# Routing tile by tile, and a first group picked in columns, in an encoder with a mixture of experts

## The diff under test

Each tile's choice (`choose`) and placing (`place`) runs by itself. The first tile's logits, choice and positions run during the output projection of the second tile, whose last chunk is done in halves (`out_last`). The second tile is added, transposed and put into columns in halves as well. The first quad is picked directly in columns: the product with `xs` as weights gives the transposed tokens, the first tile's part of it before the second tile is routed. The scaled tokens `xs` are written tile by tile before the choice. The gates, the weighted selection and the count for further rounds stand behind the first pick, in the first quad, and in every quad the transposes of `selw` stand behind the products with w1 and w3. The last ring slot is released by the second tile's logits, as before.

```diff
-KVB, WOB, OB, KSTB, RTB = (0, 2), ((0, 2), (4, 2)), (2, 0), (0, 1, 7, 6), (0, 4)
+NBANK = {0: (0, 2), 1: (4, 6), 2: (4, 6), 3: (0, 2), 4: (6, 4)}
+KVB, WOB, OB, KSTB = (0, 2), ((0, 2), (4, 2)), (2, 0), (0, 1, 7, 6)
+LGB, POSB, CNTB = (4, 6), (5, 7), 2
...
-                 5: (ring_used, 6), 0: (ring_used, PRE0), 6: (ring_used, PRE0), 9: (rt_mm[0], 1)}
+                 5: (ring_used, 6), 0: (ring_used, PRE0), 6: (ring_used, PRE0), 9: (rt_mm[0], 2)}
...
-                 5: (rt_mm[1], 1)}
+                 5: (rt_mm[1], 2)}
...
+                    if i in (2, 4) and a == 1 and k == 3:
+                        t.then_inc(n_trh[i // 2 - 1], 1)
...
+            def out_last(l):
+
+                for half in range(2):
+                    t = pe.matmul(ps[:, WOB[l][1] + half, :], mixTs[l][:, 5, P:2 * P],
+                                  wow[l][1][:, 1, 512 * half:512 * half + 512], start=False, stop=True)
+                    if half == 0:
+                        t.then_inc(wo_half[l], 1)
+                t.then_inc(ring_used, 2)
+
             def logits(l, a):
 
                 pe.wait_ge(s_small, SMALL)
-                pe.wait_ge(n_hT, TT * (2 * l + 2) + a + 1)
                 for k in range(KC):
-                    t = pe.matmul(ps[:, RTB[l], a * 64:a * 64 + NG + NE], hTs[l][:, k, a * P:(a + 1) * P], wlog[:, l, k, :],
+                    if a == 1 and k == 0:
+                        pe.wait_ge(n_half[l], 1)
+                    elif k == 0 or (a == 1 and k == 4):
+                        pe.wait_ge(n_hT, TT * (2 * l + 2) + a + 1)
+                    t = pe.matmul(ps[:, LGB[l], a * 64:a * 64 + NG + NE], hTs[l][:, k, a * P:(a + 1) * P], wlog[:, l, k, :],
                                   start=k == 0, stop=k == KC - 1)
+                t.then_inc(rt_mm[l], 1)
+
+            def positions0(l):
+
+                pe.wait_ge(rt_m[l], 1)
+                pe.matmul(ps[:, POSB[l], 0:NE], tri, msk[:, 0, :], start=True, stop=True).then_inc(rt_p[l], 1)
+
+            def positions1(l):
+
+                pe.wait_ge(rt_m[l], 2)
+                pe.matmul(ps[:, POSB[l], NE:2 * NE], ones, msk[:, 0, :], start=True, stop=False)
+                pe.matmul(ps[:, POSB[l], NE:2 * NE], tri, msk[:, 1, :], start=False, stop=True).then_inc(rt_p[l], 1)
+
+            def counts(l):
+
+                pe.matmul(ps[:, CNTB, 0:NE], ones, msk[:, 0, :], start=True, stop=False)
+                pe.matmul(ps[:, CNTB, 0:NE], ones, msk[:, 1, :], start=False, stop=True).then_inc(rt_p[l], 1)
+
+            def pick(a, ks):
+
+                for k in ks:
+                    t = pe.matmul(ps[:, k // 4, (k % 4) * P:(k % 4) * P + P], xs[:, a, k::KC],
+                                  sel[:, a].rearrange("p e s -> p (e s)"), start=a == 0 and k % 4 == 0,
+                                  stop=a == 1 and k % 4 == 3)
                 return t
 
             def route(l):
 
-                rb = RTB[l]
...
-            def quad(rn, l, c, pair, n0, sel_count, sliced=()):
+                i = 2 * l + 2
+                pe.wait_ge(sel_a0[l], 1)
+                pick(0, range(0, 4))
+                pe.wait_ge(res[l], 3)
+                transpose_tile(i, xres, 1, NBANK[i][1])
+                pick(0, range(4, 8))
+                logits(l, 1)
+                keep_warm(3, NBANK[i][1])
+                positions1(l)
...
-            def quad(rn, l, c, pair, n0, sel_count, sliced=()):
+            def quad(rn, l, c, pick_count, pair, n0, sel_count, sliced=()):
...
+                if pick_count is None:
+                    pick(1, range(KC)).then_inc(rn.sig.gathered, 1)
+                    counts(l)
+                else:
+                    for half in range(2):
+                        for a in range(TT):
+                            t = pe.matmul(ps[:, half, :], sel[:, a].rearrange("p e s -> p (e s)"),
+                                          xs[:, a, half * 512:half * 512 + 512], start=a == 0, stop=a == TT - 1)
+                        t.then_inc(rn.sig.picked, 1)
+                    pe.wait_ge(rn.sig.picked_sb, pick_count * 2 + 2)
+                    for k in range(KC):
+                        t = pe.transpose(ps[:, k // 4, (k % 4) * P:(k % 4) * P + P], xrow[:, k::KC], ident)
+                    t.then_inc(rn.sig.gathered, 1)
...
             out_proj(0, 1, (6,), 5)
             pe.wait_ge(at_oT, N1)
             out_proj(0, 0, (5,), 5).then_inc(ring_used, 2)
-            out_proj(0, 1, (7, 0, 1, 2), 5)
+            out_proj(0, 1, (7,), 5)
             pe.wait_ge(res[0], 1)
             transpose_tile(2, xres, 0, NBANK[2][0])
-            out_proj(0, 1, (3, 4), 5)
+            out_proj(0, 1, (0, 1), 5)
             logits(0, 0)
-            out_proj(0, 1, (5,), 5).then_inc(ring_used, 2)
-            keep_warm(1, RTB[0] + 1)
-            pe.wait_ge(res[0], 2)
-            transpose_tile(2, xres, 1, NBANK[2][1])
+            out_proj(0, 1, (2, 3), 5)
+            positions0(0)
+            out_proj(0, 1, (4,), 5)
+            out_last(0)
             route(0)
             experts(0)
...
             out_proj(1, 0, (0, 1, 2, 3, 4, 5), 5).then_inc(wo_mm, 1)
             pe.wait_ge(m_cp, 4)
-            out_proj(1, 1, (0, 1, 2), 5)
+            out_proj(1, 1, (0,), 5)
             pe.wait_ge(res[1], 1)
             transpose_tile(4, xres, 0, NBANK[4][0])
-            out_proj(1, 1, (3, 4), 5)
+            out_proj(1, 1, (1,), 5)
             logits(1, 0)
-            out_proj(1, 1, (5,), 5).then_inc(ring_used, 2)
-            keep_warm(1, RTB[1] + 1)
-            pe.wait_ge(res[1], 2)
-            transpose_tile(4, xres, 1, NBANK[4][1])
+            out_proj(1, 1, (2, 3), 5)
+            positions0(1)
+            out_proj(1, 1, (4,), 5)
+            out_last(1)
             route(1)
             experts(1)
...
+            def choose(l, a, rms):
+
+                vals, lgg, lge = lg[:, a, :], lg[:, a, 0:NG], lg[:, a, NG:NG + NE]
+                top_g, top1, top2, at = (sc[:, j, a:a + 1] for j in (0, 3, 4, 15))
+                dve.wait_ge(rt_mm[l], a + 1)
+                link(V.scalar_tensor_tensor(vals, ps[:, LGB[l], a * 64:a * 64 + NG + NE], rms, rbias[:, l, :],
+                                            ALU.mult, ALU.add))
+                link(V.tensor_reduce(top_g, lgg, AX_X, ALU.max))
+                link(V.scalar_tensor_tensor(gpen[:, a, :], lgg, top_g, iotam[:, 0:NG], ALU.is_equal, ALU.mult))
+                link(V.tensor_reduce(at, gpen[:, a, :], AX_X, ALU.min))
+                link(V.tensor_scalar(gpen[:, a, :], iotam[:, 0:NG], at, -BIG, ALU.not_equal, ALU.mult))
+                link(V.tensor_tensor(me[:, a, :].rearrange("p (g e) -> p g e", g=NG), lge.rearrange("p (g e) -> p g e", g=NG),
+                                     gpen[:, a, :].unsqueeze(2).to_broadcast([P, NG, EG]), ALU.add))
+                link(V.tensor_reduce(top1, me[:, a, :], AX_X, ALU.max))
+                link(V.scalar_tensor_tensor(t32a[:, a, :], me[:, a, :], top1, iotam[:, 0:NE], ALU.is_equal, ALU.mult))
+                link(V.tensor_reduce(at, t32a[:, a, :], AX_X, ALU.min))
+                link(V.tensor_scalar(oh1[:, a, :], iotam[:, 0:NE], at, None, ALU.is_equal))
+                link(V.scalar_tensor_tensor(t32b[:, a, :], oh1[:, a, :], -2 * BIG, me[:, a, :], ALU.mult, ALU.add))
+                link(V.tensor_reduce(top2, t32b[:, a, :], AX_X, ALU.max))
+                link(V.scalar_tensor_tensor(t32a[:, a, :], t32b[:, a, :], top2, iotam[:, 0:NE], ALU.is_equal, ALU.mult))
+                link(V.tensor_reduce(at, t32a[:, a, :], AX_X, ALU.min))
+                V.scalar_tensor_tensor(msk[:, a, :], iotam[:, 0:NE], at, oh1[:, a, :], ALU.is_equal, ALU.add).then_inc(rt_m[l], 1)
+
+            def place(l, a, done):
+
+                dve.wait_ge(rt_m[l], a + 1)
+                link(V.tensor_scalar(t32a[:, a, :], msk[:, a, :], -1000.0, 1000.0, ALU.mult, ALU.add))
+                dve.wait_ge(rt_p[l], a + 1)
+                link(V.tensor_tensor(ppos[:, a, 0:NE], t32a[:, a, :], ps[:, POSB[l], a * NE:(a + 1) * NE], ALU.add))
+                V.tensor_tensor(sel[:, a], iota.unsqueeze(1).to_broadcast([P, E4, CAP]),
+                                ppos[:, a, 0:E4].unsqueeze(2).to_broadcast([P, E4, CAP]), ALU.is_equal).then_inc(done, 1)
+
+            def add_and_route(l):
 
                 i = 2 * l + 2
-                for a in range(TT):
-                    if a == 0 and l == 0:
-                        dve.wait_ge(ring_used, PRE0 - 2)
-                    elif a == 0:
-                        dve.wait_ge(wo_mm, 1)
+                if l == 0:
+                    dve.wait_ge(ring_used, PRE0 - 2)
+                else:
+                    dve.wait_ge(wo_mm, 1)
+                V.tensor_tensor(xres[:, 0, :], xres[:, 0, :],
+                                ps[:, WOB[l][0]:WOB[l][0] + 2, :].rearrange("p b n -> p (b n)"), ALU.add).then_inc(res[l], 1)
+                dve.wait_ge(s_small, SMALL)
+                columns(i, 0, hTs[l])
```

(105 more changed lines are left out.)

41 lines of the change are left out of this document (6 added, 35 removed).

## What the kernel has to compute

```python
xt = rms_norm(x, norm_ffn[i]).reshape(-1, D)
g_prob = softmax(xt @ w_group + b_group)
g_gate, g_idx = top_k(g_prob, 1)
e_logits = (xt @ w_router + b_router).reshape(n_tok, 4, 8)
e_logits = take_along_axis(e_logits, g_idx[:, :, None], axis=1)[:, 0]
top_l, top_i = top_k(e_logits, 2)
gate = softmax(top_l) * g_gate
expert = g_idx * 8 + top_i
# each expert on its tokens, added up by the gates
y[tok] += gate * ((silu(xt[tok] @ w1[e]) * (xt[tok] @ w3[e])) @ w2[e])
x = x + y
```

## The kernel as it stood

| | us |
|---|---|
| median of three runs | 1217.07 |
| the profiled execution | 1216.38 |
| its span in the profile | 1214.6 |
| TensorE busy | 872.8 (72%) |
| VectorE busy | 228.6 (19%) |
| ScalarE busy | 167.7 (14%) |
| data moved | 444.01 MB, mean 366 GB/s |
| chain that ended last | DMA 49%, TensorE 44%, VectorE 3% |

### Profiler output for the unedited kernel

One profiled execution on the slowest core, in us unless ns is written; L12 is line 12 of the kernel. 1 busy time (PEld: TensorE's weight loads), 2 busy tenths in 40 slices (PEclk: granted clock), 3 DMA queues, 4 the chain that ended last, 5 costly groups with the idle time before them and its releaser, 6 DMA issues.

```text
span 1214.6 us, 11517 instructions
## 1 busy us (share of the span) xinstructions
PE 872.8 (72%) x5108; PEld 409.5 (34%) x5108; DVE 228.6 (19%) x398; ACT 167.7 (14%) x346; POOL 12.8 (1%) x9
## 2 busy tenths in 40 slices
PE   7999998564876565746689999874746565565756
PEld 5678443121432121212257655321212121212222
DVE  2324241010011010101036341410101010101012
ACT  2233211000001000000026331110101000000001
POOL 0300000000000000000000000000000000000000
PEclk9999999887898778878899999996969687978788
DMA  9973569999999999999998018899999999999996
GB/s 350 273 256 127 208 238 430 427 426 430 424 430 428 426 428 428 428 425 428 410 302 344 3 68 332 348 430 428 428 426 429 428 427 430 426 427 428 428 420 250
DMA packets 78262, 444.01 MB, mean 366 GB/s; under 512 B 31872, under 2 KB 41216, under 8 KB 55552
## 3 DMA queue, kind: packets, MB, share of 16 engines
q1 hardware_dynamic: 77488, 441.83, 89.4%
q10 hardware_dynamic: 720, 1.39, 0.3%
HBM read 442.15 MB, written 1.05 MB: 365 GB/s over the span
## 4 chain that ended last, share of the span: by engine, by line
DMA 49%; PE 44%; DVE 3%; issue 2%; SPq 1%; ACT 1%; DVEq 0%; ACTq 0%
DMA ring<-in_moe_w 48%; PE ps L683 12%; PE ps L687 6%; PE ps L597 5%; PE ps L633 5%; PE ps L815 4%; PE ps L666 2%; PE ps L877 2%; PE ps L748 1%; PE ps L606 1%; PE ps L625 1%; PE ps L616 1%; PE ps L643 1%; PE ps L583 1%; SPq L443 1%
## 5 line engine op out<-in xcount | busy, mean ns | idle before, releaser
L683 PE MATMUL ps<-ring,work 128*32 128x512 f32 x2048 | 260.2, 667 | 176.9 <-DMA ring<-in_moe_w 171.2
L687 PE MATMUL ps<-ring,work 128*32 128x512 f32 x1024 | 138.6, 699 | 109.2 <-DMA ring<-in_moe_w 106.5
L683 PEld LDWEIGHTS ps<-ring,work 128*32 128x32 f32 x2048 | 77.3, 121 | 348.3 <-issue 346.4
L687 PEld LDWEIGHTS ps<-ring,work 128*32 128x32 f32 x1024 | 37.5, 126 | 198.6 <-issue 191.3
L1419 DVE TENSOR_TENSOR xres<-xres,ps 128x512 f32<-128x512 f32 x64 | 44.0, 687 | 290.1 <-PE ps L748 290.1
L666 PE MATMUL ps<-xs,work 128*128 128x512 f32 x128 | 61.4, 625 | 10.7 <-issue 9.1
L597 PE MATMUL ps<-ring 128*128 128x384 f32 x192 | 63.7, 489 | 0.0
L1414 DVE TENSOR_TENSOR work<-work,ps 128x512 f32<-128x512 f32 x16 | 11.0, 688 | 274.4 <-PE ps L683 274.4
L748 PE MATMUL ps<-work 128*128 128x512 f32 x128 | 59.2, 605 | 0.0
L633 PE MATMUL ps<-ring 128*128 128x512 f32 x128 | 57.1, 596 | 0.0
L1085 ACT COPY work<-ps 128x512 f32<-128x512 f32 x16 | 9.4, 586 | 310.3 <-PE ps L712 310.3
(11 more groups left out here) (203 smaller groups left out, 641.7 us busy)
## 6 DMA issues: line engine op xcount, KB each, us to landing
ring<-in_moe_w SPq DMA_DIRECT2D x190, 2048.0 KB, 29.9
ring<-in_w_out SPq DMA_DIRECT2D x4, 2048.0 KB, 18.2
ring<-in_na_w_in SPq DMA_DIRECT2D x6, 1024.0 KB, 12.0
ring<-in_gla_w_in SPq DMA_DIRECT2D x1, 6144.0 KB, 20.5
ring<-in_na_w_in SPq DMA_DIRECT2D x1, 4096.0 KB, 19.7
ring<-in_moe_w SPq DMA_DIRECT2D x4, 1024.0 KB, 23.8
ring<-in_na_rpb SPq DMA_DIRECT2D x12, 192.0 KB, 5.9
ring<-in_gla_w_in SPq DMA_DIRECT2D x6, 384.0 KB, 4.3
```

The lines of the kernel that those rows point to most:

```text
L683: return pe.matmul(ps[32 * e:32 * e + 32, 4 + m, :], xsel[:, k, 32 * e:32 * e + 32], w, start=k == 0, stop=k == KC - 1, tile_position=(0, ...
L687: return pe.matmul(ps[32 * e:32 * e + 32, 6 + half, :], actT[:, j, 32 * e:32 * e + 32], w, start=j == 0, stop=j == 3, tile_position=(0, 32 ...
```

## Timing with the edit

The edit hardly moved the run time (-0.3%).

The changed kernel takes 1213.73 us (median of seven runs, 1212.7 to 1214.94), beside 1217.42 us for the kernel before in seven runs on the same chip: ratio 0.997, 95% interval [0.996, 0.9979]. Run again beside the experiments it took 1212.60 us against 1216.94, ratio 0.9964 [0.9951, 0.9978]. It is faster by 3.7 to 4.3 us, a third of the 11.5 us that were forecast, and outside the stated range.

What follows compares the result with a forecast made beforehand. The prediction took the transfers of expert weights, at some 430 GB/s, to bound the kernel. Closing both holes and allowing for slips gave 1217.1 - 12.3 + 0.8 = 1205.6 us, range 1202.5 to 1208.8.

Steps and rivals of the forecast that it cites:

- a hole of 6.9 and 5.4 us in the stream: Expert-weight stream before the expert stages of layers 0 and 1: delivery missing against 428 GB/s, 12.3 us together.
- Products start 6 to 8 us earlier, enough to close both holes: First products of the expert stage: 7.2 us after the logits instead of 13.9, closing the holes of both layers.
- The pick in columns, put at about 2 us: Second tile's pick before the first products: about the size of sixteen transposes at 1.17 us per eight.
- The logits were taken to end where they did: End of layer 1's logits, 759.2 us before the change: the start for counting 13.9 against 7.2 us.
- Choice, positions and placing, put at 4.5 us: One tile's routing behind the logits: 15 linked operations, 3.6 us, then positions and placing, about 0.9 us.
- The 0.8 us taken off for later slots of the projection: Slots read by the output projection: released about when they were, with 0.8 us allowed for slips.

Runs made afterwards that it cites:

- a run that scatters by 3 us: The first tile's positions placed one chunk of the output projection later than in the changed kernel; 1212.18 us, ratio 0.9963.

## Review

### Why the prediction was wrong

The main cause of the measured outcome: while the first quad waits for routing, the ring is full and the stream of expert weights stands still; it restarts when the first slice of w1 has been read. The change made that moment 2.8 us earlier in layer 0 and, counted within the layer, about 2.7 us in layer 1, and the stream got ahead by 2.8 and 1.6 us, 4.4 us together, where 4.3 us were measured (1216.94 to 1212.60 us). With four filling products (5.4 and 3.7 us) put ahead of the last pick, the products started 8.2 us later and the kernel took 8.7 us longer (1221.31 us); with the second tile's choice taken off the path it took 1209.61 us.

- **What bounds the kernel was right.** The prediction read a hole of 6.9 and 5.4 us in the stream from the delivered rate. It is there, and its shrinking accounts for the gain.
- **"Products start 6 to 8 us earlier, enough to close both holes" failed.** They started 2.8 and 2.7 us earlier, so 3.5 us of the hole stayed open in either layer. The prediction let 7.2 us stand between the end of the logits and the start of the products, where the kernel before has 13.9. Its terms, in layer 1:
  - *The pick in columns, put at about 2 us, took 4.1.* This is the largest miss, 2.1 us. It was sized by transposes (1.17 us for eight, which makes 2.3 for sixteen); but its sixteen TensorE instructions take 0.23 us each even at the granted clock of 1.00, against 0.15 for a transpose.
  - *The logits were taken to end where they did.* From the end of the projection to the end of the logits it took 6.3 us instead of 5.8, because pieces of 1.77 and 1.90 us of the first tile's pick stand in between, and the projection itself ended 0.8 us later within the layer: 1.3 us together. With these pieces moved behind the logits, that stretch took 4.3 us.
  - *Choice, positions and placing, put at 4.5 us, took 5.0* (from 757.7 to 762.7 us), against 7.6 before. The choice took 3.7 us, as summed; positions and placing took 1.3 us instead of 0.9.
  - Together 3.9 us, which within 0.1 us is what parts the 6.7 us of that sum (13.9 - 7.2) from 2.7.
- **Where the 2.6 us between 7.6 and 5.0 came from.** 1.4 us are the choice for one tile instead of two (3.7 us instead of 5.1), 1.33 us the scaling of both tiles, which stood behind the choice and now runs ahead of it. About half of this gain would thus be had without routing tile by tile; that is read from the chains, and no run made that change alone.
- **A term that was missing.** The final norm's 0.5 MB are issued behind the gates' exponentials. The change moved those into the first quad, and so the load from 763.3 to 768.6 us, into the restart of layer 1's stream. With the load put back early, the stream got ahead by 2.5 instead of 1.6 us in that layer. The kernel took 1211.14 us, 1.5 us less, of which 0.6 us lies ahead of the edit.
- **The 0.8 us taken off for later slots of the projection was not needed.** In layer 0 they came free 1.0 us later, yet the stream got ahead by as much as the products moved: a refill that ends in front of a hole may end later for nothing.
- **Earlier products aren't an earlier slot.** With the first tile's pick moved behind the logits, the products started 1.95 and 2.5 us earlier than in the changed kernel (0.6 of the 2.5 from ahead of the edit), but 1.8 and 2.0 us were lost again while the granted clock stood at 0.50, and the slots came free hardly earlier; the kernel took 1211.76 us, which the intervals don't tell from the changed kernel's time. In the changed kernel itself the lower clock covers the pick alone (0.50 from 169 to 172 us) and is back at 1.00 for the products; at the higher clock the same sixteen took 3.69 us, so it costs some 0.4 us a layer there. Slices that hold no change of level show only 1.00 and 0.50, the levels of 2.4 and 1.2 GHz. The Trainium skill, page "TensorE: Matmul & The Clock Gate", section "What's actually happening", says "the default state is throttled, and activity releases the throttle". The traces agree in so far as the clock came back while TensorE was busy without a pause (the changed kernel's second run: 2.00 us of 2 from 169 to 171 us at 0.50, and 1.00 from 173 us on).
- **The pick in columns is not where the gain came from.** With the first quad picked in rows again and the rest of the change left in, the kernel took 1212.59 us, as much as the changed kernel's 1212.60. In columns, the stretch from the last pick to the products is 1.4 us shorter (4.9 us instead of 6.3), and the pieces ahead of the logits cost 2.0 us.

### What to carry to other kernels

Where a ring of buffers feeds a stream, cost a change of the stage ahead of it at the moment when the first buffer is freed, and check it by the bytes delivered in a window that begins and ends at full rate: here that gave six of seven times within 0.6 us, and the seventh, of a run that scatters by 3 us, within 1.5. Work taken from behind a critical step and put ahead of it ("the first tile's part is ready anyway") costs whatever the engine had no idle time for: here 3.7 us of it put the logits 2.0 us later. And when instructions move, look at what their queue issues behind them: a transfer that nobody waits for can land in the one stretch where bandwidth is short.

### What the runs showed of the hardware

- A float32 product with 128 columns of weights and 128 moving columns is much dearer than a transpose of that size: eight of them, sixteen instructions, took 3.69 us at the clock of 1.00 and 4.1 to 4.2 us where it was 0.50 for most of the time, beside eight transposes in 1.17 us. The weight loads are recorded as busy for 3.90 of the 4.10 us. One such load lasts 336 ns in the median, against 192 ns in the logits, whose sixteen instructions load as many columns and took 1.72 us. They differ in two ways: the pick reads its weights with a step of eight columns (`xs[:, a, k::KC]`), and it has 128 moving columns, the logits 36. Which of them costs the time no run shows. The Trainium skill, page "TensorE: Matmul & The Clock Gate", section "Weight-path perf modes — Fast Weight Load (FWL) and DoubleRow", says that the fast weight load is not used for FP32; no run here has another type to compare with.
- The halved clock costs those sixteen instructions 0.4 to 0.5 us. It shows in full in products with 512 moving columns and 32 columns of weights: the first 32 took 3.69 us at 1.00 and 5.67 us when the clock was 0.50 at their start, the whole 128 took 14.06 us and 15.8 to 16.2 us.
- The clock fell in every kernel with column picks, though TensorE was counted busy for most of the time: in the run with the pick behind the logits it was busy 1.33 to 2.00 us of each 2 us from 163 to 171 us, and the clock went from 1.00 over 0.85 to 0.50. In the kernel before, and in layer 0 of the run with the rows pick, it stayed at 1.00 through the whole stretch. The column pick is neither needed nor enough: it also fell in layer 1 of the run with the rows pick (0.50 from 755 to 761 us; before that TensorE had been idle for 0.8 and 0.4 us around eight transposes, and the logits were running), and it stayed at 1.00 in layer 1 of the run with four filling products ahead of the column pick. Which of idle time, short products and weight loads brought it down was not tried apart.
